# A hybrid decoder trunk on eight cores: the steps' order set anew, and the row sums of the layer norm's mean added on GpSimd

## Chip, cores and metric

The kernel runs as one program on the 8 cores of one Trainium2 chip. The cores do not exchange data: each computes its own stretch of the sequence, with the tokens ahead of it that its results depend on. The metric is the device time of the slowest core, in microseconds (us). "Before" is the kernel without the change.

## What is computed

Four post-norm layers on x of shape (2, 4096, 2048). In each, one input projection feeds a sliding-window attention (window 128, 16 heads of 64, 2 key/value heads, a learned sink per head) and a pooling mixer; both are gated, joined and projected out, a gated per-layer embedding is added, and a layer norm closes the layer.

```python
def hybrid_layer(x, p_i, w_in, b_in, w_out, sinks, w_pool, pool_scale, w_ple, w_gate_ple,
                 ln_gain, ln_bias, bias_hqk, valid):
    h = jnp.einsum('bsd,dc->bsc', x, w_in) + b_in
    q, k, v, g_attn, u_pool, g_pool = jnp.split(h, SPLIT_POINTS, axis=-1)
    a = banded_sink_attention(q, k, v, sinks, bias_hqk, valid) * jax.nn.silu(g_attn)
    b = multiscale_pool(u_pool, w_pool, pool_scale) * jax.nn.silu(g_pool)
    mix = jnp.einsum('bsc,cd->bsd', jnp.concatenate([a, b], axis=-1), w_out)
    ple = jax.nn.sigmoid(jnp.einsum('bsd,de->bse', x, w_gate_ple)) * jnp.einsum('bsp,pd->bsd', p_i, w_ple)
    return layer_norm(DEEPNORM_ALPHA * x + mix + ple, ln_gain, ln_bias)
```

## The kernel before

A core holds 1024 tokens of its own and 512 ahead of them. Features lie on the 128 partitions and tokens along the row, so x is 16 tiles (`X`, f32, and its bf16 copy `XB`). The work is cut into nine **passes**, each one layer over 3, 4 or 5 blocks of 128 tokens: N = 512, 512, 384, 640, 640, 512, 640, 384, 640 tokens in passes 0 to 8.

A pass has 66 **slots**. In each slot TensorE (PE) does one **chunk**: 16 matmuls against one weight tile of 128 output features. A weight tile is 128x2048 in bf16 (512 KB, read as 1 MB of f32 and cast by the DMA); GpSimd's queue (POOL) issues its transfer into the ring `WS` of 4 places, so tile n waits for chunk n-4. Slots 0 to 49, the **attention phase**, are K, V, 8 Q, 8 GA (attention gate), 8 U and 8 GP (pooling input and gate) and 16 G (embedding gate). Slots 50 to 65, the **O phase**, are the 16 chunks of the output projection, which read `AB`.

Small steps are set between a chunk's matmuls. For each head pair j and token block i there is a **unit**: S (scores, L351); on VectorE (DVE) score plus bias (L751) and its maximum (L757); exp on ScalarE (ACT, L569); recip on DVE (L770); norm on GpSimd (L909, two instructions); T (transposes, L363); turn, T's copy out of PSUM, on ACT (L576); PV (values, L379); and AB, its gating, on DVE (L777). E (L391, then L713 on DVE) adds the embedding, M (L403, then L704) maps the pooling. On U, DVE does sum (L672, L678) and diff (L689). All transfers of p (`PB`, L895) and the carry of the last keys and values to the next pass (L931, L933) are POOL steps too.

In the O phase each chunk d is followed by y on DVE (L784, adds into X), square on ACT (L583), sum_y (L791, adds X into `SG`) and sum_sq (L797, into `HP`) on DVE. At the pass's end follow high (ACT, L590) and low (DVE, L802), which split both sums in bf16 halves; stat (L415, L416, PE, sums over partitions); chain (13 DVE instructions, L826 to L841, for mean and reciprocal root); and 16 times ln (DVE L847, L849; ACT L596, L599), which run inside the next pass, since that works on other tokens.

The order is written by hand: `Pass.order` sorts the 50 chunks by wished slots, and `schedule` gives every step a time in slots (t0 = 66p) and sorts each engine's list by it. Each engine runs its list in that order, and a step waits by semaphores for what it needs. No time in the list is waited for: it only orders.

```python
                t = t0 + 3.3 + 5.6 * j + 5.6 * i / P.nb
                tensor.append((t, "S", p, j, i))
                pool.append((t + NORM, "norm", p, j, i))
                tensor.append((t + TRANSPOSE, "T", p, j, i))
                tensor.append((t + VALUES, "PV", p, j, i))
            pool.append((t0 + 50.0, "carry", p))
        pool.append((t0 - 17, "p", p))
```

Of the kernel before, what the change touches and what calls it, by code (L numbers as in the profile page):

```python
# [35 lines left out]
RECIP, NORM, TRANSPOSE, VALUES = 0.9, 1.1, 1.9, 2.7  # L36
GATE = 4.4
# [32 lines left out]
class Pass:  # L70
# [18 lines left out]
    def order(self):  # L89

        want = [(0, "K", 0), (1, "V", 0), (2, "Q", 0)]
        for j in range(8):
            if j:
                want.append((5.6 * j - 0.9, "Q", j))
            want.append((5.6 * j + GATE, "GA", j))
        for g in range(4):
            want += [(11.5 * g + 3.2, "U", 2 * g), (11.5 * g + 5.2, "U", 2 * g + 1)]
            want += [(11.5 * g + 9.4, "GP", 2 * g), (11.5 * g + 11.4, "GP", 2 * g + 1)]
        want += [(3.9 + 3.0 * d, "G", d) for d in range(DC)]
        return [(name, k) for _, name, k in sorted(want)]  # L100


def schedule():

    tensor, scalar, vector, pool, sync = [], [], [], [], []
    for p in range(len(PASSES)):
# [4 lines left out]
        for s, (name, k) in enumerate(order):  # L111
# [3 lines left out]
            if name == "K":  # L115
                scalar.append((t + 1.05, "K", p, 0))
            elif name == "V":
                vector.append((t + 1.05, "V", p, 0))
            elif name == "Q":
                scalar.append((t + 1.05, "Q", p, k))  # L120
            elif name == "GA":
                scalar.append((t + 1.05, "GA", p, k))
                vector.append((t + 1.3, "GA", p, k))
            elif name == "U":
                scalar.append((t + 1.05, "U", p, k))
                if not P.heads_layer:
                    pool.append((t + 0.6, "restore", p, k))
                if not P.ends_layer:
                    pool.append((t + 1.4, "save", p, k))
                for a in range(k // 2 + 1):  # L130
                    vector.append((t + 1.3 + 0.12 * a, "sum", p, k, a))
                vector.append((t + 1.9, "diff", p, k))
            elif name == "GP":
                scalar.append((t + 1.05, "GP", p, k))
                vector.append((t + 1.3, "GP", p, k))
                if k % 2 == 0:
                    pool.append((t - 2.0, "wp", p, k // 2))
                for n, piece in enumerate(P.pieces):
# [62 lines left out]
def build_program(counts):  # L201
# [400 lines left out]
    def vector(dve):  # L602
# [26 lines left out]
        for step in to_vector:  # L629
# [156 lines left out]
            elif what == "sum_y":  # L786
                after_own()
                if k == 1:
                    dve.wait_ge(*dve_did["AB", p, 7, len(P.groups) - 1])
                first = X[:, 0, P.x0:P.x0 + N] if k == 1 else SG[:, 0:N]  # L790
                dve.tensor_tensor(out=SG[:, 0:N], in0=first, in1=X[:, k, P.x0:P.x0 + N], op=ALU.add).then_inc(  # L791
                    *dve_did.of(("sum_y", p, k)))
# [59 lines left out]
    def gpsimd(pool):  # L852
# [10 lines left out]
        pool.dma_start(out=WS[:, 0, :], in_=wA_d[0, 0]).then_inc(*w_landed[0].of(0))  # L863
        for q in range(4):
# [7 lines left out]
        for step in to_pool:  # L872
            what = step[1]
            if what == "w":
                if step[2:] != (0, "K", 0):
# [27 lines left out]
            elif what == "norm":  # L903
# [3 lines left out]
                for h in range(2):  # L907
# [3 lines left out]
                                           *pool_did.of(("norm", p, k, i) if h else ("norm0", p, k, i)))  # L911
            elif what == "restore":
# [172 lines left out]
```

## Time and profile before

| | us |
|---|---|
| median of 3 runs (2848.16 to 2964.0) | 2850.09 |
| the profiled execution's own time | 2848.8 |
| its span on the slowest core, core 7 (cores 2825.3 to 2847.2) | 2847.2 |
| busy in the span: PE | 2572.3 (90%) |
| DVE | 1710.4 (60%) |
| ACT | 1170.6 (41%) |
| POOL | 816.8 (29%) |

The span is the time from the first to the last instruction of a core. "Busy" counts the time in which an engine has an instruction in work; DMA issues and waits are not in it. A wait is the idle time of an engine ahead of an instruction, and its releaser is what ended it. PE's granted clock is given as a share of 2.4 GHz.

### The profile page before, as it was taken

The numbers are of one execution on the slowest core, as the hardware profiler recorded it, in microseconds if no ns is written. First come the engines' busy times: TensorE is split into PE (matmuls) and PEld (weight loads), VectorE is DVE, ScalarE is ACT, GpSimd is POOL, SyncE is SP. The second block draws the span as 40 slices with busy tenths as digits, with TensorE's granted clock in tenths as the row PEclk, the third lists the DMA queues.
The fourth block names the chain that finished last, engine by engine and source line by source line (L and its number), as shares of the span: only waits on it lengthen the run. The fifth ranks groups of instructions, "written<-read, shape, count | busy, mean of one in ns | idle before, by whom it ended". The sixth has DMA issues, their size and how long they took to land.

```text
span 2847.2 us, 55497 instructions; the slowest of 8 cores (2825.3 to 2847.2 us)
## 1 busy us (share of the span) xinstructions
PE 2572.3 (90%) x17908; PEld 1426.5 (50%) x17908; DVE 1710.4 (60%) x3022; ACT 1170.6 (41%) x2533; POOL 816.8 (29%) x1499
## 2 busy tenths in 40 slices
PE   5988999998889999999999989999999888999992
PEld 3444444445545555555555444455555444555551
DVE  1545566556646666566665766566665665566657
ACT  1433155415523554145541455245541454254422
POOL 2333143314322332123331333123331333133310
PEclk9999999999999999999999999999999999999996
DMA  9998989899997665866668777866658798977672
GB/s 139 170 182 154 155 152 162 145 157 156 163 164 126 114 111 95 131 104 116 111 101 124 123 126 126 143 118 114 114 96 136 127 157 149 156 134 128 121 116 85
DMA packets 157045, 377.38 MB, mean 133 GB/s; under 512 B 19808, under 2 KB 74592, under 8 KB 156768
## 3 DMA queue, kind: packets, MB, share of 16 engines
q0 software_dynamic: 124368, 334.48, 72.9%
q1 hardware_dynamic: 32400, 39.35, 4.6%
q8 instruction: 156, 2.56, 0.4%
q14 instruction: 121, 0.99, 0.1%
HBM read 699.81 MB, written 8.39 MB: 249 GB/s over the span
## 4 chain that ended last, share of the span: by engine, by line
PE 64%; DVE 13%; issue 9%; DMA 6%; ACT 6%; POOL 1%; DVEq 1%; ACTq 0%; SPq 0%; POOLq 0%
PE psum L488 54%; DMA ws<-wO 4%; ACT sc L569 2%; DVE sc L751 2%; PE psum L379 2%; PE psum L363 2%; PE psum L391 2%; DMA bt<-bias 2%; DVE nm L757 2%; PE psum L351 2%; PE psum L458 1%; DVE x L847 1%; ACT tt L542 1%; PE psum L403 1%; DMA ws<-wA 1%
## 5 line engine op out<-in xcount | busy, mean ns | idle before, releaser
L488 PE MATMUL psum<-xb,ws 128*128 128x512 bf16 (+2 forms) x10448 | 1826.9, 320 | 5.4 <-ACT sc L569 2.4
L488 PEld LDWEIGHTS psum<-xb,ws 128*128 128x128 bf16 x10448 | 880.1, 98 | 682.6 <-issue 27.1
L488 PE MATMUL psum<-ab,ws 128*128 128x512 bf16 (+2 forms) x3328 | 545.7, 326 | 38.7 <-DMA ws<-wO 35.0
L569 ACT ACTIVATE sc<-sc,nm 128x257 bf16<-128x257 f32 x608 | 306.3, 507 | 590.2 <-DVE nm L757 587.7
L909 POOL TENSOR_SCALAR sc<-sc,rd 128x256 bf16<-128x256 bf16 x608 | 360.1, 597 | 545.0 <-DVE rd L770 520.8
L488 PEld LDWEIGHTS psum<-ab,ws 128*128 128x128 bf16 x3328 | 284.1, 99 | 297.1 <-issue 61.8
L861 POOL DMA_DIRECT2D ws<-wA x305 | 167.8, 550 | 641.0 <-PE psum L488 318.2
L583 ACT ACTIVATE tt<-x 128x640 f32<-128x640 f32 (+2 forms) x135 | 88.4, 655 | 460.1 <-DVE x L784 460.1
L751 DVE TENSOR_TENSOR sc<-psum,bt 128x512 f32<-128x512 f32 x304 | 208.3, 685 | 92.5 <-PE psum L351 91.8
L784 DVE SCALAR_TENSOR_TENSOR x<-psum,x 128x640 f32<-128x640 f32 (+2 forms) x144 | 103.8, 721 | 242.1 <-PE psum L488 242.1
L576 ACT ACTIVATE pt<-psum 128x512 bf16<-128x512 bf16 x304 | 178.7, 588 | 132.9 <-PE psum L363 132.2
L757 DVE TENSOR_REDUCE nm<-sc 128x2 f32<-128x514 f32 x304 | 209.5, 689 | 32.1 <-DVE sc L751 0.9
L713 DVE SCALAR_TENSOR_TENSOR tt<-tt,psum 128x512 f32<-128x512 f32 (+1 forms) x208 | 112.6, 542 | 150.9 <-PE psum L391 96.2
L861 POOL DMA_DIRECT2D ws<-wO x144 | 76.8, 534 | 404.2 <-PE psum L488 389.3
L363 PE MATMUL psum<-idb,sc 128*128 128x128 bf16 x1216 | 118.8, 221 | 39.2 <-POOL sc L909 32.8
L861 POOL DMA_DIRECT2D ws<-wG x144 | 80.0, 555 | 238.9 <-PE psum L488 158.1
L379 PE MATMUL psum<-pt,vv 128*128 128x128 bf16 x1216 | 117.4, 219 | 33.8 <-ACT pt L576 32.7
L599 ACT ACTIVATE x<-x,colst 128x640 f32<-128x640 f32 (+2 forms) x144 | 120.7, 838 | 45.7 <-DVE x L849 31.5
L363 PEld LDWEIGHTS psum<-idb,sc 128*128 128x128 bf16 x1216 | 84.3, 98 | 96.4 <-issue 56.1
L351 PE MATMUL psum<-kk,qb 128*128 128x512 bf16 x304 | 116.3, 383 | 16.8 <-DVE sc L751 11.6
L561 ACT ACTIVATE tt<-psum 128x640 f32<-128x640 f32 (+2 forms) x144 | 88.2, 612 | 97.8 <-PE psum L488 73.3
L379 PEld LDWEIGHTS psum<-pt,vv 128*128 128x128 bf16 x1216 | 83.3, 98 | 88.3 <-issue 50.9
(93 smaller groups left out, 2202.6 us busy)
## 6 DMA issues: line engine op xcount, KB each, us to landing
ws<-wA POOLq DMA_DIRECT2D x306, 512.0 KB, 6.6
ws<-wG POOLq DMA_DIRECT2D x144, 512.0 KB, 6.4
ws<-wO POOLq DMA_DIRECT2D x144, 512.0 KB, 7.1
bt<-bias SPq DMA_DIRECT2D x72, 256.0 KB, 6.6
we<-wE POOLq DMA_DIRECT2D x144, 64.0 KB, 4.9
x<-xT SPq DMA_DIRECT2D x32, 256.0 KB, 8.5
outT<-x SPq DMA_DIRECT2D x16, 320.0 KB, 2.2
wp<-wP POOLq DMA_DIRECT2D x36, 128.0 KB, 5.2
```

The lines of the kernel that those rows point to most:

```text
L351: pe.matmul(bank(B_S).rearrange("p (a b) -> p a b", a=2), lhsT=QB[:, j % 2, 128 * i:128 * i + 128], rhs=KK[:, :, 128 * i:128 * i + 256], s ...
L363: mm = pe.transpose(out[:, 256 * h + 128 * k:256 * h + 128 * k + 128], probs[:, 128 * k:128 * k + 128], IDB[:, :])
L379: mm = pe.matmul(out, lhsT=VV[:, i + k, 64 * h:64 * h + 128], rhs=PT[:, b, 128 * n:128 * n + 128], start=(n == 0), stop=(n == 3))
L488: mm = pe.matmul(PS(base + lo, base + hi), lhsT=W[:, dc, :], rhs=src[:, lo:hi], start=(m == 0), stop=(m == DC - 1))
L569: act.activation(out=s.bitcast(BF16)[:, 0:257], in_=s[:, 0:257], func=AF.Exp, bias=NM[:, b, h:h + 1], accum_out=DEN[:, b, h:h + 1]).then_i ...
L576: act.activation(out=PT[:, u % 2, :], in_=bank(B_T).bitcast(BF16)[:, 0:512], func=AF.Copy).then_inc(*act_did.of(("turn", p, k, i)))
L599: act.activation(out=xs, in_=xs, func=AF.Identity, bias=col(l, C_B + k), scale=col(l, C_G + k)).then_inc(*act_did.of(("ln", p, k)))
L713: dve.scalar_tensor_tensor(out=t, in0=t, scalar=1.0, in1=bank(B_AUX, hi - lo), op0=ALU.add, op1=ALU.mult).then_inc(*dve_did.of(("E", p, k, ...
L751: dve.tensor_tensor(out=SC[:, b, :, 0:256].rearrange("p h (a b) -> p h a b", a=2), in0=bank(B_S).rearrange("p (h a b) -> p h a b", h=2, a= ...
L757: dve.tensor_reduce(out=NM[:, b, :], in_=SC[:, b, :, 0:257], axis=mybir.AxisListType.X, op=ALU.max, negate=True).then_inc(*dve_did.of(("sc ...
L861: pool.dma_start(out=WS[:, n % RING, :], in_=src).then_inc(*w_landed[n % RING].of(n))
L909: pool.tensor_scalar(out=probs, in0=probs, scalar1=RD[:, b, h:h + 1], scalar2=1.0, op0=ALU.mult, op1=ALU.mult).then_inc(*pool_did.of(("nor ...
```

## The change

Constants of the order get names and new values, some steps get other ones; the weights of V are issued between the second and the third quarter of x at the program's start; `sum_y` moves from DVE's list to POOL's, and `high` waits for it there.

```diff
-RECIP, NORM, TRANSPOSE, VALUES = 0.9, 1.1, 1.9, 2.7
-GATE = 4.4
+UNIT = 3.35
+RECIP, NORM, TRANSPOSE, VALUES = 0.9, 1.1, 2.0, 3.0
+QUERY, GATE = -0.9, 4.35
+MIX, MAP = 2.8, 9.9
+PLE = 3.3
+STAT, CHAIN, APPLY = 1.05, 0.035, 3.95
+SUM, DIFF, PRODUCT, RESID = 1.75, 3.2, 1.5, 2.0
+EMBED, SUM_Y, SUM_SQ, SQUARE = 1.5, 1.35, 1.1, 1.2
...
-            want += [(11.5 * g + 3.2, "U", 2 * g), (11.5 * g + 5.2, "U", 2 * g + 1)]
-            want += [(11.5 * g + 9.4, "GP", 2 * g), (11.5 * g + 11.4, "GP", 2 * g + 1)]
-        want += [(3.9 + 3.0 * d, "G", d) for d in range(DC)]
+            want += [(11.5 * g + MIX, "U", 2 * g), (11.5 * g + MIX + 2.0, "U", 2 * g + 1)]
+            want += [(11.5 * g + MAP, "GP", 2 * g), (11.5 * g + MAP + 2.0, "GP", 2 * g + 1)]
+        want += [(PLE + 3.0 * d, "G", d) for d in range(DC)]
...
-                    vector.append((t + 1.3 + 0.12 * a, "sum", p, k, a))
-                vector.append((t + 1.9, "diff", p, k))
+                    vector.append((t + SUM + 0.12 * a, "sum", p, k, a))
+                vector.append((t + DIFF, "diff", p, k))
...
-                    tensor.append((t + 1.3 + 0.3 * n, "E", p, k, n))
+                    tensor.append((t + EMBED + 0.3 * n, "E", p, k, n))
...
-                t = t0 + 3.3 + 5.6 * j + 5.6 * i / P.nb
+                t = t0 + UNIT + 5.6 * j + 5.6 * i / P.nb
...
-            pool.append((t0 + 50.0, "carry", p))
+            pool.append((t0 + 51.4, "carry", p))
...
-        pool.append((t0 - 17, "p", p))
+        pool.append((t0 - 14.5, "p", p))
...
-                vector.append((t + 1.3, "sum_y", p, d))
-                vector.append((t + 1.5, "sum_sq", p, d))
+                pool.append((t + SUM_Y, "sum_y", p, d))
+                vector.append((t + SUM_SQ, "sum_sq", p, d))
...
-        vector += [(t + 1.95 + 0.11 * n, "chain", p, n) for n in range(13)]
+        vector += [(t + STAT + 0.85 + (0.11 if last else CHAIN) * n, "chain", p, n) for n in range(13)]
...
                 act.wait_ge(*dve_did["sum_sq", p, DC - 1])
+                act.wait_ge(*pool_did["sum_y", p, DC - 1])
...
+        weights(0, "K", 0)
+        first_x(0)
+        first_x(1)
+        weights(0, "V", 0)
+        first_x(2)
+        first_x(3)
...
+            elif what == "sum_y":
+                p, d = step[2:]
+                P = passes[p]
+                pool.wait_ge(*dve_did["y", p, d])
+                if d == 1:
+                    pool.wait_ge(*dve_did["AB", p, 7, len(P.groups) - 1])
+                else:
+                    pool.wait_ge(*pool_did["sum_y", p, d - 1])
+                first = X[:, 0, P.x0:P.x0 + P.N] if d == 1 else SG[:, 0:P.N]
+                pool.tensor_tensor(out=SG[:, 0:P.N], in0=first, in1=X[:, d, P.x0:P.x0 + P.N], op=ALU.add).then_inc(
+                    *pool_did.of(("sum_y", p, d)))
```

Three places show what the tables do. First POOL's list from the last unit of pass 0 into its O phase (`ws<-wO` is a weight tile of the output projection, `pb<-pT` the p transfer for the next pass, `kk<-kk` and `vv<-vv` the carry). Before:

```order
L861 DMA ws<-wO 128x2048
L909 TENSOR_SCALAR sc<-sc,rd 128x256 x2
L889 DMA we<-wE 128x256
L861 DMA ws<-wO 128x2048
L895 DMA pb<-pT 128x2x512
L861 DMA ws<-wO 128x2048
L931 COPY kk<-kk 128x2x128
L933 COPY vv<-vv 128x192
L861 DMA ws<-wO 128x2048 x13
```

The same place of the change, where `sg<-x` and `sg<-sg,x` are sum_y:

```order
L862 DMA ws<-wO 128x2048
L916 TENSOR_SCALAR sc<-sc,rd 128x256 x2
L896 DMA we<-wE 128x256
L862 DMA ws<-wO 128x2048 x4
L949 COPY kk<-kk 128x2x128
L951 COPY vv<-vv 128x192
L902 DMA pb<-pT 128x2x512
L862 DMA ws<-wO 128x2048
L928 TENSOR_TENSOR sg<-x 128x512
L862 DMA ws<-wO 128x2048
L928 TENSOR_TENSOR sg<-sg,x 128x512
L862 DMA ws<-wO 128x2048
```

Three more weight tiles now stand ahead of the carry and the p transfer, and each later one has a sum_y behind it.

Second, DVE's list where pass 0 ends and pass 1 begins (`uu`, `uw` are the low halves, `mr`, `rb` the statistics, `vv<-psum,vbt` the V chunk's way out of PSUM, `hp`, `sg` temporaries of the chain). Before:

```order
L784 SCALAR_TENSOR_TENSOR x<-psum,x 128x512
L791 TENSOR_TENSOR sg<-sg,x 128x512
L797 TENSOR_TENSOR hp<-hp,tt 128x512
L802 TENSOR_TENSOR uu<-sg,uu 128x512
L802 TENSOR_TENSOR uw<-hp,uw 128x512
L813 TENSOR_SCALAR mr<-psum 128x512
L813 TENSOR_SCALAR rb<-psum 128x512
L826 TENSOR_TENSOR hp<-mr 128x512
L645 TENSOR_TENSOR vv<-psum,vbt 128x4x2x64
L828 SCALAR_TENSOR_TENSOR sg<-rb,hp 128x512
L831 TENSOR_SCALAR rb<-sg 128x512
L836 TENSOR_TENSOR hp<-rb 128x512
```

With the change:

```order
L792 SCALAR_TENSOR_TENSOR x<-psum,x 128x512
L798 TENSOR_TENSOR hp<-hp,tt 128x512
L803 TENSOR_TENSOR uu<-sg,uu 128x512
L803 TENSOR_TENSOR uw<-hp,uw 128x512
L814 TENSOR_SCALAR mr<-psum 128x512
L814 TENSOR_SCALAR rb<-psum 128x512
L827 TENSOR_TENSOR hp<-mr 128x512
L829 SCALAR_TENSOR_TENSOR sg<-rb,hp 128x512
L832 TENSOR_SCALAR rb<-sg 128x512
L837 TENSOR_TENSOR hp<-rb 128x512
L839 SCALAR_TENSOR_TENSOR hp<-hp,sg 128x512
L653 TENSOR_TENSOR vv<-psum,vbt 128x4x2x64
```

The last sum_y is gone from ahead of the last sum_sq, and V's step moved behind four more steps of the chain.

Third, DVE's list in pass 1 around U of chunk 4 and the unit of heads 4, block 2 (`uw` are the sums, `sc<-psum,bt` the scores, `nm<-sc` their maximum, `df` the difference). Before:

```order
L849 TENSOR_TENSOR x<-x,mr 128x512
L672 TENSOR_TENSOR uw<-uu 128x527
L678 TENSOR_TENSOR uw<-uw 128x525
L678 TENSOR_TENSOR uw<-uw 128x521
L751 TENSOR_TENSOR sc<-psum,bt 128x2x256
L757 TENSOR_REDUCE nm<-sc 128x2
L689 SCALAR_TENSOR_TENSOR df<-uw,uu 128x512
```

With the change:

```order
L850 TENSOR_TENSOR x<-x,mr 128x512
L759 TENSOR_TENSOR sc<-psum,bt 128x2x256
L765 TENSOR_REDUCE nm<-sc 128x2
L680 TENSOR_TENSOR uw<-uu 128x527
L686 TENSOR_TENSOR uw<-uw 128x525
L686 TENSOR_TENSOR uw<-uw 128x521
L658 SCALAR_TENSOR_TENSOR sg<-tt,sg 128x512
```

The scores now stand ahead of the three sums.

## Rows read from the trace of the kernel before

**Rows 1.** The page's first line.

```profile
span 2847.2 us, 55497 instructions; the slowest of 8 cores (2825.3 to 2847.2 us)
```

**Rows 2.** PE's waits: line waited at, releaser: us in total, times, longest.

```profile
PE psum L488 <- DMA ws<-wO: 35.0, 20, 5.7
PE psum L363 <- POOL sc L909: 32.8, 23, 3.5
PE psum L379 <- ACT pt L576: 32.7, 28, 2.5
...
PE psum L391 <- DVE tt L713: 10.6, 13, 1.7
...
PE psum L391 <- DVE rd L770: 9.7, 6, 3.1
```

**Rows 3.** Stretches: length, busy per engine (instructions), granted clock, DMA share, GB/s.

```profile
273.10:336.00 62.90, 57.55 (x260) 25.62 (x259) 31.14 (x45) 10.07 (x16) 10.33 (x20) 0.97 0.92 155
...
806.90:860.90 54.00, 45.33 (x261) 25.16 (x260) 25.12 (x45) 8.36 (x16) 9.70 (x18) 0.97 1.00 164
...
1133.50:1208.10 74.60, 72.06 (x519) 40.39 (x518) 37.28 (x46) 11.77 (x16) 10.39 (x20) 0.98 0.79 123
...
1797.10:1858.40 61.30, 57.46 (x260) 25.61 (x259) 31.14 (x45) 10.07 (x16) 10.33 (x20) 0.97 0.89 145
...
2128.20:2201.20 73.00, 70.46 (x519) 39.74 (x518) 37.29 (x46) 11.77 (x16) 9.77 (x18) 1.00 0.73 123
2201.20:2404.60 203.40, 171.44 (x1119) 101.37 (x1117) 135.51 (x265) 102.00 (x220) 69.38 (x125) 0.93 0.86 146
...
2723.90:2794.10 70.20, 70.20 (x518) 39.59 (x516) 37.29 (x46) 11.77 (x16) 6.88 (x13) 1.00 0.61 100
```

**Rows 4.** Timeline, pass 0 into its O phase: start, us, instruction, [idle before <-releaser].

```profile
275.71 0.71 POOL L895 DMA_DIRECT2D pb<-pT  x1 [7.91 <-PE psum L391]
...
285.99 14.19 PE L488 MATMUL psum<-ab,ws 128*128 128x512 bf16 x58 [5.34 <-DMA ws<-wO]
```

**Rows 5.** Timeline, DVE where pass 0 ends and pass 1 begins.

```profile
336.98 0.69 DVE L791 TENSOR_TENSOR sg<-sg,x 128x512 f32<-128x512 f32 x1
...
337.83 0.69 DVE L797 TENSOR_TENSOR hp<-hp,tt 128x512 f32<-128x512 f32 x1 [0.15 <-DVE sg L791]
...
346.56 0.69 DVE L645 TENSOR_TENSOR vv<-psum,vbt 128x512 bf16<-128x512 f32 x1 [1.82 <-PE psum L458]
...
347.36 0.69 DVE L828 SCALAR_TENSOR_TENSOR sg<-rb,hp 128x512 f32<-128x512 f32 x1
```

**Rows 6.** Timeline, pass 1, units of heads 4, blocks 1 and 2.

```profile
462.35 0.38 PE L351 MATMUL psum<-kk,qb 128*128 128x512 bf16 x1
...
463.24 1.60 DVE L678 TENSOR_TENSOR uw<-uw 128x525 f32<-128x525 f32 x2
...
464.76 0.68 DVE L751 TENSOR_TENSOR sc<-psum,bt 128x512 f32<-128x512 f32 x1
...
469.20 0.38 PE L379 MATMUL psum<-pt,vv 128*128 128x128 bf16 x4 [1.72 <-ACT pt L576]
```

**Rows 7.** Timeline, two norm pairs on GpSimd and DVE beside the first.

```profile
66.07 0.69 DVE L725 SCALAR_TENSOR_TENSOR x<-x,tt 128x512 f32<-128x512 f32 x1
66.15 1.42 POOL L909 TENSOR_SCALAR sc<-sc,rd 128x256 bf16<-128x256 bf16 x2 [2.16 <-DVE rd L770]
...
72.31 0.93 POOL L909 TENSOR_SCALAR sc<-sc,rd 128x256 bf16<-128x256 bf16 x2
```

**Rows 8.** Timeline, the program's start: K's last quarter of x, V's weights, V, Q.

```profile
28.29 1.86 PE L444 MATMUL psum<-xb,ws 128*128 128x384 bf16 x8 [1.91 <-DMA xb<-xT]
...
34.30 1.62 POOL L861 DMA_DIRECT2D ws<-wA  x3
...
44.23 1.86 PE L458 MATMUL psum<-ws,ab 128*128 128x128 bf16 x16 [10.12 <-DMA ws<-wA]
...
51.50 4.81 PE L488 MATMUL psum<-xb,ws 128*128 128x512 bf16 x26
```

More of the change, by code:

```diff
@@ L93, in order @@
             if j:
[L94 removed]
+                want.append((5.6 * j + QUERY, "Q", j))
             want.append((5.6 * j + GATE, "GA", j))
         for g in range(4):
[L97 to L99 removed]
+            want += [(11.5 * g + MIX, "U", 2 * g), (11.5 * g + MIX + 2.0, "U", 2 * g + 1)]
+            want += [(11.5 * g + MAP, "GP", 2 * g), (11.5 * g + MAP + 2.0, "GP", 2 * g + 1)]
+        want += [(PLE + 3.0 * d, "G", d) for d in range(DC)]
         return [(name, k) for _, name, k in sorted(want)]
@@ L138, in schedule @@
                 for n, piece in enumerate(P.pieces):
-                    tensor.append((t + 1.45 + 0.3 * n, "M", p, k, n))
-                    vector.append((t + 1.55 + 0.3 * n, "M", p, k, n))
+                    tensor.append((t + PRODUCT + 0.3 * n, "M", p, k, n))
+                    vector.append((t + PRODUCT + 0.1 + 0.3 * n, "M", p, k, n))
             elif name == "G":
@@ L144, in schedule @@
                 for n, piece in enumerate(P.pieces):
-                    tensor.append((t + 1.3 + 0.3 * n, "E", p, k, n))
-                    vector.append((t + 1.4 + 0.3 * n, "E", p, k, n))
-                vector.append((t + 1.85, "X", p, k))
+                    tensor.append((t + EMBED + 0.3 * n, "E", p, k, n))
+                    vector.append((t + EMBED + 0.1 + 0.3 * n, "E", p, k, n))
+                vector.append((t + RESID, "X", p, k))
         for j in range(8):
-            sync.append((t0 + 3.3 + 5.6 * j - 4.5, "bias", p, j))
+            sync.append((t0 + UNIT + 5.6 * j - 4.5, "bias", p, j))
             if P.has_first:
-                vector.append((t0 + 3.3 + 5.6 * j - 2.0, "mask", p, j))
+                vector.append((t0 + UNIT + 5.6 * j - 2.0, "mask", p, j))
             for i in range(P.nb):
-                t = t0 + 3.3 + 5.6 * j + 5.6 * i / P.nb
+                t = t0 + UNIT + 5.6 * j + 5.6 * i / P.nb
                 tensor.append((t, "S", p, j, i))
@@ L173, in schedule @@
             vector.append((t + 1.05, "y", p, d))
-            scalar.append((t + 1.2, "square", p, d))
+            scalar.append((t + SQUARE, "square", p, d))
             if d:
-                vector.append((t + 1.3, "sum_y", p, d))
-                vector.append((t + 1.5, "sum_sq", p, d))
+                pool.append((t + SUM_Y, "sum_y", p, d))
+                vector.append((t + SUM_SQ, "sum_sq", p, d))
         t = t0 + SLOTS
@@ L182, in schedule @@
         for n in range(3 if P.N > 512 else 2):
-            tensor.append((t + 1.1 + 0.3 * n, "stat", p, n))
-            vector.append((t + 1.2 + 0.3 * n, "stat", p, n))
-        vector += [(t + 1.95 + 0.11 * n, "chain", p, n) for n in range(13)]
+            tensor.append((t + STAT + 0.3 * n, "stat", p, n))
+            vector.append((t + STAT + 0.1 + 0.3 * n, "stat", p, n))
+        vector += [(t + STAT + 0.85 + (0.11 if last else CHAIN) * n, "chain", p, n) for n in range(13)]
         for d in range(DC):
-            at = t + 4.0 + (0.5 if last else 2.7) * d
+            at = t + (4.0 if last else APPLY) + (0.5 if last else 2.7) * d
             vector.append((at, "ln", p, d))
@@ L785, in vector @@
                                          op1=ALU.add).then_inc(*dve_did.of(("y", p, k)))
[L786 to L792, printed above, removed]
             elif what == "sum_sq":
@@ L861, in weights, with first_x @@
             pool.dma_start(out=WS[:, n % RING, :], in_=src).then_inc(*w_landed[n % RING].of(n))
-        pool.dma_start(out=WS[:, 0, :], in_=wA_d[0, 0]).then_inc(*w_landed[0].of(0))
-        for q in range(4):
+        def first_x(q):
             pool.dma_start(out=XB[:, 4 * q:4 * q + 4, 16:528],
@@ L874, in gpsimd @@
             if what == "w":
-                if step[2:] != (0, "K", 0):
+                if step[2:] not in ((0, "K", 0), (0, "V", 0)):
                     weights(*step[2:])
```

## The prediction, as it was put on record

> **What bounds the kernel now.** I read the waits of PE first, then the stretches, then the timeline at the places that the first two pointed to. The slowest core's span is 2847.2 us [rows 1]; the profiled execution took 2848.8, so 1.6 us lie around the span, and it stands 1.3 us below the median of the runs, 2850.09. I sum against 2848.8. PE carries the kernel: it is the engine that the others serve, and in the last pass's O phase it is busy for all of the 70.2 us [rows 3]. So what can be won is PE's idle time inside the passes, and there the reader should see five named waits [rows 2]: for the output projection's weights (35.0 us), for norm ahead of T (32.8), for turn ahead of PV (32.7), and twice ahead of E (10.6 and 9.7). No transfer rate stands behind the first in most passes: the DMA share is 0.79 and 0.73 in two of those stretches, but 1.00 in an O phase with N = 384 [rows 3], and there it is a rate.
>
> **The O phase's start.** In pass 0 POOL stood 7.91 us at the p transfer, which waits for the last E, with the third weight tile of the output projection queued behind it; ten microseconds later PE stood 5.34 us for that tile [rows 4]. The last pass has neither a p transfer nor a carry, and is the control: 70.2 us against 74.6 and 73.0 in the first and the last of the three other passes with N = 640 [rows 3], so 4.4 to 2.8 us lost in each, say 11.5 together. For N = 512 the control scales to 70.2 x 512/640 = 56.2; the first and the last of three took 62.9 and 61.3, so 6.7 to 5.1 lost, say 17.5. These lengths contain the lower clock after each wait (0.97 granted) too. For N = 384 the DMA engines are saturated (share 1.00), so issuing earlier wins only the time in which they ran dry: I take 2 us each, 4. In the new order tiles 2 to 4 stand ahead of the carry and the p transfer, and when these come the last PV and the last E are done, so nothing is left to wait for. Sum 33; I take **-32**, with 20 and 40 as bounds.
>
> **The start.** The quarters of x come 1.91 + 1.86 = 3.8 us apart, and each is 1 MB, as V's weights are. So K's chunk ends 3.8 us later, and V follows it at once instead of after 10.12 us. But Q's weights now take V's old place in the queue: they are issued at about 34.30 + 3.8 = 38.1 and land as V's did, 9.9 us later, at 48.0; Q ran at 51.50 [rows 8]. That is 3.5 us; bounds 0 and 6.3 (10.12 - 3.8). I take **-3**.
>
> **The sums of the mean.** 15 instructions a pass leave DVE. Each took 0.69 us at N = 512 [rows 5], but lay in the O phase, where DVE is busy 37 of 70 us [rows 3]: removing them there is worth nothing. On GpSimd the trace shows no add of two f32 tiles. The nearest row is norm: 0.93 us for two of 256 elements with one input [rows 7], so 0.47 each; by element and doubled for the second input this gives 1.88 us for 512 and 2.35 for 640. The lower bound is DVE's own 0.69. Per chunk POOL then has a weight issue of 0.54 us (1.62/3) [rows 8] and at most 2.35 us, against 4.39 us of PE at N = 640 (70.2/16) and 3.5 at 512: it fits, and the weights queued behind sum_y on POOL are not late. It shows only at the end. The last sum_y began at 336.98 and the last sum_sq ended at 338.52 [rows 5]; on GpSimd the sum ends between 337.7 and 338.9. And the two engines get in each other's way: the same norm pair took 1.42 us instead of 0.93 while DVE ran an operation with two operands in SBUF [rows 7], and sum_sq is such an operation. If it has to wait its turn, high comes up to 1.1 us later. I take 0.5 for each of 8 boundaries, 4 us, and 1 us in the tail, where nothing hides it.
>
> The Trainium skill speaks against this part: GPSIMD Engine Reference, section 3.1, gives an add of two inputs about 2.6 cycles an element at 1.2 GHz, roughly twice VectorE's time. By that an add of 512 would be an estimated 1.1 us and one of 640 1.4 us. Its page SBUF — State Buffer, section "Who interferes with whom", calls the port that the two share an exclusive lock held for a whole instruction; the 1.42 us agree with that. By these two the end of a pass would be about 0.8 us later, by the row's bounds 0 to 1.1.
>
> **The boundary.** Before, V's step stood second in the chain, and DVE stood 1.82 us for V's chunk with twelve steps of the chain behind it, and behind those the first scores of the pass [rows 5]. Now four more steps of about 0.8 us (347.36 minus 346.56) stand ahead of V and fill that time. 8 boundaries x 1.8 = 14.6, of which PE's waits at the first units can return perhaps 12; less the 4 of the sums: **-8**, bounds +3 and -15. V's own reader comes up to 2 us later, and its PSUM place is wanted again only two chunks on.
>
> **Inside the attention phase.** T moves 0.1 slot later against S, PV 0.2 slot more against T, E 0.2 against its gate. A slot of the shortest kind lasts 203.4/50 = 4.07 us [rows 3], so 0.4, 0.8 and 0.8 us. 23 waits for norm give at most 9, 28 for turn 22, 19 ahead of E 15 [rows 2]: 46. Some waits have another cure: in pass 1 S ended at 462.73, but its scores ran only at 464.76, behind three sums of U, and the PV that ended up late stood 1.72 us [rows 6]; the scores now stand ahead. Against this, diff runs later, GA of heads 3 comes one slot earlier while the AB that frees its tile comes later, and ACT may stand there. Nor can passes with saturated DMA give much. I take **-30**, bounds 0 and -75 (nearly all of the 86). In pass 7 the granted clock was 0.93 [rows 3], a loss of 7% of 203 us, 14 us, in a stretch where PE had been idle often; with fewer waits I take half, **-6**.
>
> Sum: -32 - 3 - 8 - 30 - 6 + 1 = -78, so 2848.8 - 78 = **2771 us**.
>
> **The rivals.** (a) *Only the starts pay.* The steps of a unit hang on one another through four engines in strict order; a wait taken from T can come back ahead of S or M. For it: ACT and DVE have new neighbours everywhere. Against it: the later T and PV do not hold up anything that was on the path. 2848.8 - 32 - 3 - 5 = about 2809. (b) *DMA is the bound in more places.* The shares of 1.00 at N = 384 and 0.92 at N = 512 [rows 3] speak for it, 0.73 to 0.79 at N = 640 against. Then the two short passes and pass 0 keep their time, some 20 us of the 78: 2791. (c) *Nearly all goes.* If the order was retuned well, most of the 86 us and the clock with them: 2848.8 - 36 - 3 - 10 - 65 = about 2735. (d) *GpSimd becomes the O phase's bound.* This is the one that ends slower than before. It decides where sum_y plus the issue exceeds PE's chunk: above 3.5 - 0.5 = 3.0 us at N = 512. At 4.5 us there (5.6 at 640, 3.4 at 384) the excess of 1.5, 1.7 and about 0.5 us, 15 times in 3, 4 and 2 passes, costs 68 + 102 + 15 = 185 us: 2771 + 185 = 2956. My upper bound of 1.88 us lies well below.
>
> The Trainium skill, GPSIMD Engine Reference, section 4.1, advises against GpSimd for elementwise work; rival (d) is what that would cost here.
>
> **How the numbers follow.** Forecast 0.50, (a) 0.26, (b) 0.08, (c) 0.11, (d) 0.05. The forecast's own range is 2745 to 2797. About 2% (57 us, so 2793) is what a measurement of this kernel can tell from no change. Faster: 0.46 of the forecast, 0.04 of (b), all of (c): 0.61. Slower: most of (d), 0.04. The rest, 0.35, is the same. The range of 8 in 10 reaches from (c) to just beyond (a): 2735 to 2815.
>
> **What would show it.** Right: POOL's wait at the p transfer and PE's waits for wO gone at N = 512 and 640, O phases of about 56 and 70 us; Q at about 48 us; the DVE idle ahead of V gone; PE's waits for turn and ahead of E more than halved; sum_y between 0.7 and 2.4 us each. Wrong: O phases as long as before with sum_y as releaser of weight issues (d); new PE waits ahead of S or M as large as those gone (a); N = 384 O phases still near 54 us show the rate (b). If sum_y is far longer than norm suggests, the whole sum falls.

## The result and the profile after

| | us |
|---|---|
| before, median of 4 runs (2848.16 to 2964.0) | 2850.78 |
| after, median of 4 runs (2719.97 to 2724.39) | 2721.93 |
| ratio of after to before, with its 95% interval | 0.9551 [0.9533, 0.957] |

The changed kernel is 4.5% faster, 128 us of 2850. The forecast was 2771 and the range began at 2735, so the direction came as forecast, and the size was missed: 128 us instead of 78. One of the four runs before, at 2964.0 us, fell in a slower state of the chip, and the ratio leaves it out. Below, a difference of two ratios is turned into microseconds by 2850, and "worth" is such a difference; the intervals of the two ratios leave it open by about 7 us to either side.

The page's head, of the changed kernel, against [rows 1]; the profiled execution took 2723.5 us:

```profile
span 2721.9 us, 55641 instructions; the slowest of 8 cores (2701.2 to 2721.9 us)
...
PE 2542.6 (93%) x17908; PEld 1421.8 (52%) x17908; DVE 1680.7 (62%) x2887; ACT 1174.4 (43%) x2533; POOL 992.5 (36%) x1634
```

PE's waits after, to set against [rows 2] (line waited at, releaser: us in total, times, longest; L495, L370, L386, L398 and L422 are the old L488, L363, L379, L391 and L415):

```profile
PE psum L451 <- DMA xb<-xT: 27.2, 4, 15.6
PE psum L495 <- DMA ws<-wO: 18.9, 23, 2.4
PE psum L422 <- DVE uw L803: 18.8, 8, 6.2
PE psum L495 <- DMA ws<-wA: 18.7, 10, 5.5
PE psum L370 <- POOL sc L916: 15.9, 13, 3.0
...
PE psum L398 <- DVE tt L721: 0.9, 5, 0.2
PE psum L386 <- ACT pt L583: 0.5, 1, 0.5
```

The wait ahead of PV fell from 32.7 us to 0.5, the first of the two ahead of E from 10.6 to 0.9, and the second is gone from the list. T's and wO's about halved on these two cores; T's differs among the eight, 21.8 to 32.8 us before and 15.6 to 19.4 after. Of wO's 18.9 us 15.4 lie in the two passes with N = 384. One more wait fell, to 0.3 us, which neither [rows 2] nor the prediction has, ahead of M in the kernel before (recip, L770, follows in DVE's list on M's own reader, L704, which clears the place in PSUM that the next M takes):

```profile
PE psum L403 <- DVE rd L770: 12.5, 9, 3.1
```

What is now in front is the first transfer of x, the statistic at the boundary (L422), and weights of chunks (wA).

The stretches after, against [rows 3]: the O phases of passes 0, 2, 3, 5 and 6, the attention phase of pass 7, and the last O phase (length, busy per engine with instructions, granted clock, DMA share, GB/s):

```profile
265.60:323.60 58.00, 55.98 (x260) 25.27 (x259) 28.26 (x32) 10.04 (x16) 28.25 (x33) 1.00 0.98 161
773.70:825.20 51.50, 44.21 (x259) 24.12 (x258) 23.89 (x31) 8.34 (x16) 23.78 (x31) 1.00 1.04 172
1087.80:1158.10 70.30, 70.30 (x521) 39.80 (x518) 34.34 (x33) 11.72 (x16) 31.86 (x33) 1.00 0.74 120
1712.30:1768.20 55.90, 55.90 (x260) 25.34 (x259) 28.60 (x32) 10.05 (x16) 28.21 (x33) 1.00 0.96 156
2029.70:2100.00 70.30, 70.30 (x521) 39.80 (x519) 34.03 (x33) 11.74 (x16) 31.19 (x31) 1.00 0.76 119
2100.00:2285.10 185.10, 165.68 (x1119) 99.30 (x1118) 134.90 (x264) 101.10 (x220) 73.61 (x127) 0.97 0.94 160
2597.90:2668.10 70.20, 70.20 (x519) 39.53 (x516) 33.69 (x33) 11.69 (x16) 28.82 (x27) 1.00 0.59 101
```

With N = 640 PE is busy for the whole of each O phase, as only the last one was before. With N = 384 the share of DMA is 1.04 and 7.3 us of PE's time stay idle. The last line of the same view over the eight attention phases of passes 1 to 8, first before:

```profile
sum 1934.30, PE 1800.34 PEld 1025.89 DVE 1254.67 ACT 968.53 POOL 642.22; mean PE 225.04 PEld 128.24 DVE 156.83 ACT 121.07 POOL 80.28
```

and after:

```profile
sum 1845.90, PE 1783.05 PEld 1026.82 DVE 1247.60 ACT 971.26 POOL 648.42; mean PE 222.88 PEld 128.35 DVE 155.95 ACT 121.41 POOL 81.05
```

That is 88 us less: PE's idle time in them fell from 134 to 63 us, and the same matmuls were busy 17 us less. Here lies most of the gain, and most of what the prediction missed. On the slowest cores the nine O phases give another 30.

POOL where pass 0 ends, against [rows 4]: the p transfer follows the carry with no wait, and sum_y behind the weight issue takes 1.27 us:

```profile
270.73 0.41 POOL L949 COPY kk<-kk 128x256 bf16<-128x256 bf16 x1
271.07 0.35 POOL L951 COPY vv<-vv 128x192 bf16<-128x192 bf16 x1
271.36 0.70 POOL L902 DMA_DIRECT2D pb<-pT  x1
273.66 0.56 POOL L862 DMA_DIRECT2D ws<-wO  x1 [1.60 <-PE psum L495]
274.24 1.27 POOL L928 TENSOR_TENSOR sg<-x 128x512 f32<-128x512 f32 x1
```

DVE at the boundary, against [rows 5]: the last sum_sq of pass 0, then the chain and V's step without an idle gap between them:

```profile
325.46 1.16 DVE L798 TENSOR_TENSOR hp<-hp,tt 128x512 f32<-128x512 f32 x1 [0.95 <-ACT tt L590]
...
335.13 0.69 DVE L839 SCALAR_TENSOR_TENSOR hp<-hp,sg 128x512 f32<-128x512 f32 x1
335.74 0.69 DVE L653 TENSOR_TENSOR vv<-psum,vbt 128x512 bf16<-128x512 f32 x1
```

DVE in pass 1 at heads 4, block 2, against [rows 6]: the scores run at once, and the sums of U behind them:

```profile
444.91 0.69 DVE L759 TENSOR_TENSOR sc<-psum,bt 128x512 f32<-128x512 f32 x1 [1.06 <-PE psum L358]
...
446.50 0.71 DVE L680 TENSOR_TENSOR uw<-uu 128x527 f32<-128x527 f32 x1
447.31 1.51 DVE L686 TENSOR_TENSOR uw<-uw 128x525 f32<-128x525 f32 x2
```

PE at the program's start, against [rows 8]: K's last full quarter of x, V, and Q:

```profile
32.83 1.87 PE L451 MATMUL psum<-xb,ws 128*128 128x384 bf16 x8 [2.70 <-DMA xb<-xT]
...
37.42 1.82 PE L465 MATMUL psum<-ws,ab 128*128 128x128 bf16 x16
...
48.27 7.19 PE L495 MATMUL psum<-xb,ws 128*128 128x512 bf16 x28 [5.46 <-DMA ws<-wA]
```

### The profile page after: what moved, and what is told of

Read it like the earlier page. It is cut to its first block, busy times and chain, and to the rows that moved or that the text cites. A ratio compares the mean times of both kernels' runs of the same rounds, so it can differ in the third digit from the quotient of the medians.

```text
span 2721.9 us, 55641 instructions; the slowest of 8 cores (2701.2 to 2721.9 us)
## 1 busy us (share of the span) xinstructions
PE 2542.6 (93%) x17908; PEld 1421.8 (52%) x17908; DVE 1680.7 (62%) x2887; ACT 1174.4 (43%) x2533; POOL 992.5 (36%) x1634
## 4 chain that ended last, share of the span: by engine, by line
PE 77%; DMA 8%; DVE 7%; issue 5%; ACT 2%; POOL 1%; DVEq 0%; ACTq 0%; SPq 0%; POOLq 0%
PE psum L495 66%; DMA ws<-wO 3%; PE psum L370 2%; PE psum L386 2%; PE psum L398 2%; PE psum L358 2%; DMA ws<-wA 2%; DMA ws<-wG 2%; PE psum L410 1%; PE psum L465 1%; DVE sc L759 1%; DVE x L848 1%; DVE nm L765 1%; ACT sc L576 1%; DMA bt<-bias 1%
## 5 line engine op out<-in xcount | busy, mean ns | idle before, releaser
L495 PE MATMUL psum<-xb,ws 128*128 128x512 bf16 (+2 forms) x10448 | 1824.2, 319 | 30.1 <-DMA ws<-wA 18.7
L495 PEld LDWEIGHTS psum<-xb,ws 128*128 128x128 bf16 x10448 | 873.1, 98 | 701.9 <-issue 50.6
L495 PE MATMUL psum<-ab,ws 128*128 128x512 bf16 (+2 forms) x3328 | 535.1, 322 | 19.3 <-DMA ws<-wO 18.9
L916 POOL TENSOR_SCALAR sc<-sc,rd 128x256 bf16<-128x256 bf16 x608 | 350.2, 583 | 383.6 <-DVE rd L778 370.0
L495 PEld LDWEIGHTS psum<-ab,ws 128*128 128x128 bf16 x3328 | 280.5, 98 | 270.3 <-issue 30.5
L798 DVE TENSOR_TENSOR hp<-hp,tt 128x640 f32<-128x640 f32 (+2 forms) x135 | 167.6, 1242 | 133.3 <-ACT tt L590 133.3
L928 POOL TENSOR_TENSOR sg<-sg,x 128x640 f32<-128x640 f32 (+2 forms) x126 | 168.0, 1333 | 18.9 <-DVE x L792 11.5
L370 PE MATMUL psum<-idb,sc 128*128 128x128 bf16 x1216 | 118.0, 220 | 18.1 <-POOL sc L916 15.9
L370 PEld LDWEIGHTS psum<-idb,sc 128*128 128x128 bf16 x1216 | 85.0, 98 | 68.4 <-issue 25.8
```

Of the source, the lines that this page charges most:

```text
L370: mm = pe.transpose(out[:, 256 * h + 128 * k:256 * h + 128 * k + 128], probs[:, 128 * k:128 * k + 128], IDB[:, :])
L495: mm = pe.matmul(PS(base + lo, base + hi), lhsT=W[:, dc, :], rhs=src[:, lo:hi], start=(m == 0), stop=(m == DC - 1))
L798: dve.tensor_tensor(out=HP[:, 0:N], in0=HP[:, 0:N], in1=TT[:, t_place["square", p, k][0], 0:N], op=ALU.add).then_inc(*dve_did.of(("sum_sq" ...
L916: pool.tensor_scalar(out=probs, in0=probs, scalar1=RD[:, b, h:h + 1], scalar2=1.0, op0=ALU.mult, op1=ALU.mult).then_inc(*pool_did.of(("nor ...
L928: pool.tensor_tensor(out=SG[:, 0:P.N], in0=first, in1=X[:, d, P.x0:P.x0 + P.N], op=ALU.add).then_inc(*pool_did.of(("sum_y", p, d)))
```

## The experiments

Each is compared with the kernel before. I give the ratio with its interval. "Alone" starts from the kernel before, "back" from the changed one.

**1. The O phase's start alone.** Only the carry and the p transfer move.

```diff
-            pool.append((t0 + 50.0, "carry", p))
+            pool.append((t0 + 51.4, "carry", p))
-        pool.append((t0 - 17, "p", p))
+        pool.append((t0 - 14.5, "p", p))
```

> The kernel before with the carry at slot 51.4 and the p transfer at 51.5 of the pass, nothing else. If the stalls at the O phases' starts were POOL's wait at these two, as predicted, PE's waits for wO vanish at N = 512 and 640, the O phases there take about 56 and 70 us, and the time falls by about 32 us, to 2818. If transfers are at their rate anyway (rival b), the O phases keep their 61 and 74 us and the time stays above 2840.

Measured 0.9897 [0.9875, 0.9918], so 29 us. PE's wait for wO fell to 10.4 us, and the wait ahead of PV stayed (first row 32.7 before):

```profile
PE psum L379 <- ACT pt L576: 29.3, 26, 2.5
...
PE psum L488 <- DMA ws<-wO: 10.4, 16, 2.5
```

**2. The attention phase's constants back**, all else as changed.

```diff
-RECIP, NORM, TRANSPOSE, VALUES = 0.9, 1.1, 2.0, 3.0
+RECIP, NORM, TRANSPOSE, VALUES = 0.9, 1.1, 1.9, 2.7
```

and likewise UNIT 3.3, GATE 4.4, MIX 3.2, MAP 9.4, PLE 3.9, SUM 1.3, DIFF 1.9, PRODUCT 1.45, RESID 1.85 and E at 1.3.

> The changed kernel with the constants of the attention phase as before (units, transposes, values, gates, chunk order, sums, differences, embedding), and all the rest of the change in place. By the prediction's terms for that phase (30 and 6 us) it takes 2722 + 36 = 2758. By the rival that nearly all of PE's waits there go with the new order (65 us and the clock), it takes 2722 + 85 = 2807, with the 80 us of waits for norm, turn and ahead of E back in the trace.

Measured 0.9821 [0.9802, 0.984]: these numbers alone are worth 0.0270, 77 us, more than twice what I had put on them. Its waits are those of before again:

```profile
PE psum L388 <- ACT pt L585: 29.8, 27, 2.5
PE psum L372 <- POOL sc L918: 29.0, 20, 3.5
...
PE psum L400 <- DVE tt L723: 8.8, 10, 1.7
```

So the miss lies in this part. (Run 13 shows what the table is worth where the rest of the change is absent.) Runs 3 to 6 each put one group of these constants back, runs 7 and 8 put one half each into the kernel before.

**3. The sums of U and diff back.**

```diff
-SUM, DIFF, PRODUCT, RESID = 1.75, 3.2, 1.5, 2.0
+SUM, DIFF, PRODUCT, RESID = 1.3, 1.9, 1.5, 2.0
```

> The changed kernel with only U's sums and difference at their old places in DVE's list (1.3 and 1.9 slots after the chunk instead of 1.75 and 3.2). Theory slack (T, PV and E are asked for later, so that the same waits are covered): costs 5 us or less, 2727. Theory queue (producers come earlier, because long work no longer stands ahead of scores and turns in DVE's and ACT's lists): 20 us or more, 2742, with PE's waits for turn ahead of PV back near blocks 1 of the heads where U is made.

Measured 0.9647 [0.9629, 0.9665], worth 27 us. The size is that of the theory of the lists ("queue"), but the wait that came back is not PV's, which is 3.5 us. T's wait for norm rises from 15.9 to 24.7 us, though T and PV stand where the change put them:

```profile
PE psum L370 <- POOL sc L916: 24.7, 19, 4.4
```

**4. T and PV back.**

```diff
-RECIP, NORM, TRANSPOSE, VALUES = 0.9, 1.1, 2.0, 3.0
+RECIP, NORM, TRANSPOSE, VALUES = 0.9, 1.1, 1.9, 2.7
```

> The changed kernel with only T and PV at their old places (1.9 and 2.7 slots after S instead of 2.0 and 3.0). Theory slack: most of the 65 us of waits for norm and turn come back, 40 us or more, 2762. Theory queue: the producers stay early, so that at most 15 us come back, 2737.

Measured 0.9617 [0.9596, 0.9638], worth 19 us, between the two theories. Of the 32.7 us ahead of PV only 8.4 come back, though PV stands where it stood before; the rest had other cures:

```profile
PE psum L370 <- POOL sc L916: 25.0, 19, 3.4
...
PE psum L386 <- ACT pt L583: 8.4, 17, 1.6
```

**5. The order of the chunks back.**

```diff
-QUERY, GATE = -0.9, 4.35
-MIX, MAP = 2.8, 9.9
-PLE = 3.3
+QUERY, GATE = -0.9, 4.4
+MIX, MAP = 3.2, 9.4
+PLE = 3.9
```

> The changed kernel with only the chunks' order as before (U 0.4 slot later, GP 0.5 earlier, G 0.6 later, GA 0.05 later). Theory slack: the order of the chunks moves no wait by itself, 5 us or less, 2727. Theory queue: gates and tanh again fall between the scores and turns of ACT and DVE, 15 us or more, 2737.

Measured 0.9655 [0.9627, 0.9683], worth 30 us. PE waits ahead of M for diff, 6.6 and 5.8 us (L705 is diff in the passes that hold the sequence's first positions), which it does neither before nor after the change nor in run 2, and ahead of E:

```profile
PE psum L398 <- DVE tt L721: 7.7, 9, 2.5
...
PE psum L410 <- DVE df L705: 6.6, 5, 1.7
PE psum L410 <- DVE df L697: 5.8, 5, 1.2
```

**6. E and the steps behind it back.**

```diff
-SUM, DIFF, PRODUCT, RESID = 1.75, 3.2, 1.5, 2.0
-EMBED, SUM_Y, SUM_SQ, SQUARE = 1.5, 1.35, 1.1, 1.2
+SUM, DIFF, PRODUCT, RESID = 1.75, 3.2, 1.45, 1.85
+EMBED_NEW, SUM_Y, SUM_SQ, SQUARE = 1.5, 1.35, 1.1, 1.2
+
+EMBED = 1.3
```

> The changed kernel with only E at 1.3 instead of 1.5 slots, M at 1.45 instead of 1.5 and X at 1.85 instead of 2.0. Both theories: E runs ahead of its gate's tanh again, so the wait ahead of E's second piece (10.6 us before) comes back, with the part of 9.7 us behind it: 2722 + 15 = 2737. If E's waits went with the order of the other steps, under 5 us.

Measured 0.964 [0.9623, 0.9656], worth 25 us where 15 was expected; the two waits ahead of E stand at 7.9 and 3.0 us again. The four groups add up to 27 + 19 + 30 + 25 = 101 us, and together they are worth 77.

**7. Only the readers later**: the kernel before with the starts of run 1, and T, PV, E, M and X later. The first three are what the prediction priced.

```diff
-RECIP, NORM, TRANSPOSE, VALUES = 0.9, 1.1, 1.9, 2.7
+RECIP, NORM, TRANSPOSE, VALUES = 0.9, 1.1, 2.0, 3.0
...
-                    tensor.append((t + 1.45 + 0.3 * n, "M", p, k, n))
...
+                    tensor.append((t + 1.5 + 0.3 * n, "M", p, k, n))
...
-                    tensor.append((t + 1.3 + 0.3 * n, "E", p, k, n))
...
+                    tensor.append((t + 1.5 + 0.3 * n, "E", p, k, n))
...
-                vector.append((t + 1.85, "X", p, k))
+                vector.append((t + 2.0, "X", p, k))
```

> The kernel before with the starts mended (carry and p transfer moved, 2822 by themselves) and only those constants that ask later: T 2.0, PV 3.0, E 1.5, M 1.5, X 2.0. This is the mechanism that the prediction priced for the attention phase (46 us, 30 taken). If that price was right and the rest came from the lists, it takes 2822 - 30 = 2792. If later readers were worth the whole gain, 2822 - 77 = 2745. If they give nothing unless the producers' lists are new as well, 2812 or more.

Measured 0.9722 [0.9702, 0.9742], 0.0175 below run 1: 50 us. PV's wait is 6.2 us, after 29.3 in run 1, and M's 2.5, after 12.2:

```profile
PE psum L379 <- ACT pt L576: 6.2, 6, 1.7
PE psum L403 <- DVE rd L770: 2.5, 2, 1.8
```

**8. Only the order of the lists**: the kernel before with the starts of run 1, the new order of the chunks, and the sums of U and diff behind the scores. T, PV and E keep their old times.

```diff
-GATE = 4.4
+GATE = 4.35
-            want += [(11.5 * g + 3.2, "U", 2 * g), (11.5 * g + 5.2, "U", 2 * g + 1)]
...
+            want += [(11.5 * g + 2.8, "U", 2 * g), (11.5 * g + 4.8, "U", 2 * g + 1)]
+            want += [(11.5 * g + 9.9, "GP", 2 * g), (11.5 * g + 11.9, "GP", 2 * g + 1)]
+        want += [(3.3 + 3.0 * d, "G", d) for d in range(DC)]
...
-                    vector.append((t + 1.3 + 0.12 * a, "sum", p, k, a))
-                vector.append((t + 1.9, "diff", p, k))
+                    vector.append((t + 1.75 + 0.12 * a, "sum", p, k, a))
+                vector.append((t + 3.2, "diff", p, k))
```

> The kernel before with the starts mended (2822 by themselves) and only the chunks' order and U's sums and difference as in the change; T, PV, E, M and X as before. Theory queue: the producers come earlier by themselves, 2822 - 30 = 2792 or lower. Theory slack: under 8 us, 2814. If both this and the readers' run stay well short of half of 77 us, the two parts only work together.

Measured 0.9741 [0.9725, 0.9757], 0.0156 below run 1: 44 us. T, PV and E stand no later here, and yet their waits fall; PV's, 29.3 in run 1 and 6.2 in run 7, is 15.2:

```profile
PE psum L363 <- POOL sc L909: 21.9, 15, 3.6
...
PE psum L379 <- ACT pt L576: 15.2, 21, 2.1
```

So two cures stand side by side. One starts the reader later, the other lets the step that it waits for run earlier. On the kernel of run 1 each alone gives 44 to 50 us, and the whole table 86 (run 13), nearly the sum of 94; the intervals, some 10 us, do not tell the two apart. Only in single waits do they overlap: ahead of PV the one takes away 23 of the 29.3 us, the other 14.

**9. The chain back.**

```diff
-STAT, CHAIN, APPLY = 1.05, 0.035, 3.95
+STAT, CHAIN, APPLY = 1.1, 0.11, 4.0
```

> The changed kernel with the chain's steps 0.11 slot apart again, so that V's step stands second in it (and stat and ln at their old 1.1 and 4.0). By the prediction's term (12 us of waits at the first units of a pass returned by filling DVE's idle time ahead of V) it takes 2722 + 12 = 2734. If the first units wait for something else, under 4 us.

Measured 0.9605 [0.959, 0.9621], worth 15 us. The first scores of a pass are late again (11.6 us before, 1.4 in two waits after the change):

```profile
PE psum L358 <- DVE sc L759: 11.5, 5, 3.8
```

**10. The sums on GpSimd alone**, in the kernel before: sum_y moves from DVE's list to POOL's, and `high` waits for it there.

```diff
-                vector.append((t + 1.3, "sum_y", p, d))
+                pool.append((t + 1.35, "sum_y", p, d))
...
+                act.wait_ge(*pool_did["sum_y", p, DC - 1])
...
```

> The kernel before with only sum_y on GpSimd. By the prediction it costs 0.5 us at each of 8 boundaries and 1 us in the tail: 5 us, a ratio of 1.002 to before. By rival (d) the weight issues behind sum_y come late: O phases longer than 63 and 75 us and a ratio above 1.02. If DVE's list in the O phase was a limit, the ratio is below 0.998.

Measured 1.0009 [0.9997, 1.002]: no difference that these runs can tell.

**11. The sums back on DVE**, in the changed kernel: the edit of run 10 turned round, with sum_y just ahead of sum_sq in DVE's list.

> The changed kernel with sum_y back on DVE, just ahead of sum_sq in its list. By the prediction the move to GpSimd bought nothing in the O phase and costs about 0.5 us at each of 8 boundaries and 1 us in the tail: 2722 - 5 = 2717, and PE's wait for the low halves falls from 18.8 us to about 14. If DVE's time in the O phase does matter, the time rises instead, by 5 us or more.

Measured 0.9542 [0.9527, 0.9557], against 0.9551 with them on GpSimd: not told apart. The wait at the boundary is back at its length before, 14.2 there and 18.8 after the change:

```profile
PE psum L422 <- DVE uw L809: 14.5, 7, 5.6
```

**12. The program's start back.**

```diff
-        first_x(0)
-        first_x(1)
-        weights(0, "V", 0)
-        first_x(2)
-        first_x(3)
+        for q in range(4):
+            first_x(q)
...
-                if step[2:] not in ((0, "K", 0), (0, "V", 0)):
+                if step[2:] != (0, "K", 0):
```

> The changed kernel with V's weights issued after all of x, as before. By the prediction's term it loses 3 us: 2725. The rival: V only changes places with what follows it in a queue that is full, and pass 0 ends when its transfers do, so the slowest core's time stays within 1 us of 2722.

Measured 0.9555 [0.954, 0.957], not told apart from the changed kernel's 0.9551.

**13. All but the starts and the table back**: the edits of runs 9, 11 and 12 together, with sum_y and sum_sq at their times before. Every engine's list is then that of run 1 with the whole table, and nothing else.

> The changed kernel without its three smaller parts at once: chain as before, sum_y on DVE as before, V's weights after x; the table of the attention phase and the two moves on POOL stay. Additive (128 us less 29 for the starts and 77 for the table): 2722 + 22 = 2744. By the parts one by one, as predicted (12 for the chain, 3 for the start, -5 for the sum): 2732.

Measured 0.9594 [0.9579, 0.9609], worth 12 us, and the chain alone (run 9) has 15: within the intervals it is all of the rest. Against run 1 the same run prices the table by itself: 0.9897 - 0.9594 = 0.0303, 86 us.

**14. The statistic later.** PE's longest wait at the boundary is the statistic; it stands in V's first block. Here it may stand between all blocks of V.

```diff
-            tensor.append((t + STAT + 0.3 * n, "stat", p, n))
+            tensor.append((t + 1.4 + 0.25 * n, "stat", p, n))
...
-                        if i == 0:
-                            inserts(dc)
+                        inserts((16 * i + dc + 0.5) * 128 / n - 0.5)
```

with the chain moved behind it.

> The changed kernel with small steps let in between all of V's blocks, not in the first alone, and stat at 1.4, 1.65 and 1.9 slots instead of 1.05, 1.35 and 1.65 (the chain then from 2.0). The trace of the changed kernel shows PE standing 28.5 us at stat, some 20 of them in the passes, with V's later blocks ready. If PE alone loses that time, about 12 us return, 2710, and the chain ends no later. If the first scores of a pass, which come behind the chain, are what binds there, the wait moves to the first S and T and the time stays within 3 us of 2722.

Measured 0.9528 [0.9514, 0.9542], median 2714.76 us: the fastest of all, though its interval overlaps that of the changed kernel. The longest of the statistic's waits falls by 10 us (18.8 before this edit), and about 7 come back ahead of the first scores (1.4 before it), which stand behind the chain:

```profile
PE psum L422 <- DVE uw L802: 8.6, 3, 6.2
PE psum L358 <- DVE sc L758: 8.0, 4, 4.6
```

**15. The statistic later, and the sums on DVE**: runs 14 and 11 in one.

> The run with stat later and let in between all of V's blocks (2715), with sum_y back on DVE as well. The sum on GpSimd cost the low halves about 0.5 us at each boundary and 0.6 us in the tail: if PE is still held by them at the boundaries, 2715 - 4 = 2711; if the later stat covers it, only the tail's 0.6 us return, 2714.

Measured 0.9567 [0.9535, 0.9599]. The wait for the statistic is 7.6 us, but the time is no better than that of run 14; the wide interval says no more.

## Why the prediction was right, and where it was wrong

**The O phase's start: right.** Forecast 32 us, measured 29 (run 1). The control held: with N = 640 every O phase now lasts 70.2 to 70.3 us, as the last pass did. With N = 512 the scaled 56.2 stands against 55.9 and 58.0. With N = 384 the phase of pass 2 shrank from 54.0 to 51.5 us, 2.5 instead of 2, at a DMA share of 1.04: there it is a rate. The waits for wO that are left lie there, but for 3.5 us in passes 0 and 1.

**The start: not shown.** V runs 9 us earlier than on the same core before, and Q at 48.3 instead of the forecast 48.0 (51.5 on the old slowest core). Yet run 12 puts 1 us on it, which the intervals tell neither from nothing nor from the 3. Core 3 was in pass 0 until 265.1 us before and until 265.6 now, with a DMA share of 0.98 and 0.99 in the two stretches. What PE gains at V it gives back in waits for weights: in run 12 it waits 10.9 us ahead of V and 10.4 for wA later, in the changed kernel 18.7 for wA alone. So on core 3 the step that failed is the one that carried Q's 3 us through to the end.

**The sums: right in cost, and rival (d) is out.** One sum_y takes 1.54 us at N = 640 and 1.28 at 512, inside my bounds. The rows group the engine's operations by form (busy us, mean ns):

```profile
L928 POOL TENSOR_TENSOR sg<-sg,x 128x640 f32<-128x640 f32 x56 | 86.0, 1536 | 17.1 <-DVE x L792 11.2 <-issue 0.8
...
L928 POOL TENSOR_TENSOR sg<-sg,x 128x512 f32<-128x512 f32 x42 | 53.7, 1279 | 1.2 <-DVE x L792 0.3
...
L928 POOL TENSOR_TENSOR sg<-sg,x 128x384 f32<-128x384 f32 x28 | 28.2, 1007 | 0.6
```

1.28 us is far below the 3.0 at which (d) would have decided. The price that I took for the boundaries, 4 us, is what the wait at L422 shows between runs 11 and the changed kernel (14.5 and 18.8); the times of runs 10 and 11 put 2.6 us on it, less than their intervals. The estimate by the Trainium skill, GPSIMD Engine Reference, section 3.1, was 1.1 us for 512 and 1.4 for 640. The rows stand 0.1 to 0.2 above it.

**The boundary: right.** 12 us were to come back at the first units; the chain is worth 15 (run 9), and the gap ahead of V's step is gone.

**Inside the attention phase: this is the step that failed.** I priced the later readers at 46 us, took them down to 30 for collisions and saturated DMA, and put 6 on the clock, 36 in all. The runs show 77 in this place with the rest of the change around it (run 2), and 86 on the kernel of run 1 (run 13). Two things were wrong. First, the discount: run 7, which holds the later readers alone, gives 50, and the collisions that I set against them do not show after the change. M does not wait for diff, and its longest wait is one that the kernel before had too, at 4.1 us, for the place in PSUM that the last M's reader clears:

```profile
PE psum L410 <- DVE ab L712: 4.2, 6, 0.8
```

That the 46 came so near to 50 is partly luck. From run 1 to run 7 the waits ahead of T, PV and E that I priced fell by 36 us, and another 10 came from the wait ahead of M, which was not in my sum.

Second, a term was missing. I described the scores that stand behind three sums of U [rows 6], and named the other cure, but gave it no price. The lists' order alone gives 44 us (run 8), and behind the later readers the rest of the table still adds 86 - 50 = 36. On the kernel of run 1 the table's 86 against my 36 are the 50 us that the whole prediction missed.

That saturated passes give little was right in part. Pass 2's attention phase went from 187.4 to 182.9 us, pass 0 gave nothing on core 3, but pass 7's went from 203.4 to 185.1 at a DMA share of 0.94. Of its 18 us the same 1119 matmuls, busy for 165.7 us instead of 171.4, bear 6, while the granted clock rose from 0.93 to 0.97; I had put 6. This is inside the 77.

**The tail: right.** 53.1 us before and 53.8 after, 0.7 where I took 1.

**The rivals.** (a) fell with runs 2, 7 and 8. (b) holds for pass 0 and in the main for pass 2; pass 7, as short, gave 18 us in its attention phase. (c) had the right place, and came near with 2735. I gave it 0.11, for I took the 86 us of waits as its limit, and the 12.5 ahead of M were not among them.

**The parts.** One behind the other they make up the whole: run 1's 29, then the table's 86, then the rest's 12 (run 13) are 127 of the 128. Taken out of the changed kernel the table is worth 77, so some 10 us belong to the table or to the rest, whichever comes first: the rest is worth 22 us without the table (runs 1 and 2) and 12 with it. The intervals, some 11 us here, do not exclude that the two simply add.

## What to carry to other kernels

In engines that work through fixed lists, a wait has two ends: price the later reader and the earlier producer each, go through every row of the bounding engine's waits, and look through the producer's list for work that nobody needs yet. When a mechanism is priced row by row and no row shows the collision that would eat it, do not take a third off for fear of it; leave that to the range. Where a stretch ends with its transfers, as pass 0 on core 3, an earlier start inside it gave nothing here: look at the DMA share before its gain is added.

## What was not expected of the hardware

An add on GpSimd stretches DVE's sum of squares beside it: sum_sq has a median of 1.16 us in the changed kernel, and of 0.69 in the kernel before and in run 11, where the sums are on DVE. The view of that line, first of the changed kernel:

```profile
L798 DVE TENSOR_TENSOR hp<-hp,tt x135: 621/1164/1845, 274.9 to 2670.2; 128x640 f32<-128x640 f32 x60, 128x512 f32<-128x512 f32 x45, 128x384 f32<-128x384 f32 x30
```

then of run 11 (shortest, median, longest in ns):

```profile
L804 DVE TENSOR_TENSOR hp<-hp,tt x135: 557/693/827, 278.1 to 2666.8; 128x640 f32<-128x640 f32 x60, 128x512 f32<-128x512 f32 x45, 128x384 f32<-128x384 f32 x30
```

At the boundary above, the sum_sq that started at 325.46 ran until 326.62, beside this sum_y of POOL:

```profile
324.78 1.28 POOL L928 TENSOR_TENSOR sg<-sg,x 128x512 f32<-128x512 f32 x1
```

sum_y ended at 326.06, so sum_sq took 0.56 us from there, nearly its whole time alone. The Trainium skill, SBUF — State Buffer, section "Who interferes with whom", calls the port pair that the two engines share an exclusive lock, and says that a VectorE instruction with two SBUF inputs contends for it with a GpSimd instruction that reads SBUF. The 0.56 us agree with that. I had expected the lock for one sum at each boundary; it shows in most of the 135. No run shows a cost of it inside the O phases, where DVE is busy for 34 of 70 us.

The second thing is one of the lists and not of the chip: the four groups of constants, put back one at a time, cost 101 us, and 77 together; the intervals leave this difference of 24 open by some 20. If two groups cured the same wait, putting back one alone would cost less than its share, not more. The cost above it comes with waits that only the mixed lists have, such as M's for diff in run 5, 12.4 us that stand neither before, nor after, nor in run 2. So the worth of one edit depends on which others stand.
